# Running sums of the mLSTM gates: float32 products replaced by bfloat16 products of a three-part split

**Trace summary.** One profiled execution on the slowest core, in us unless ns is written; L12 is line 12 of the kernel. 1 busy time (PEld: TensorE's weight loads), 2 busy tenths in 40 slices (PEclk: granted clock), 3 DMA queues, 4 the chain that ended last, 5 costly groups with the idle time before them and its releaser, 6 DMA issues.

```text
span 1574.8 us, 30018 instructions; the slowest of 8 cores (1569.2 to 1574.8 us)
## 1 busy us (share of the span) xinstructions
PE 1532.1 (97%) x9961; PEld 920.4 (58%) x9961; DVE 1174.3 (75%) x2276; ACT 808.1 (51%) x1626; POOL 405.2 (26%) x447
## 2 busy tenths in 40 slices
PE   6998999999999999999999999999999999999996
PEld 3566787886555555555555555555555555555553
DVE  4547776666898777878788755588887788878786
ACT  4437766557654443535476322345653444444676
POOL 3220030000523222212345200222421222222464
PEclk9999999999999999999999999999999999999998
DMA  9990000005701600800700520610600500800115
GB/s 147 189 216 2 2 2 1 2 2 82 115 7 22 100 1 2 121 1 1 108 1 1 68 41 1 96 26 1 92 10 1 86 16 1 120 1 1 42 45 129
DMA packets 51736, 74.86 MB, mean 48 GB/s; under 512 B 1408, under 2 KB 39808, under 8 KB 51584
## 3 DMA queue, kind: packets, MB, share of 16 engines
q0 software_dynamic: 37248, 55.61, 23.7%
q1 hardware_dynamic: 14336, 17.33, 4.4%
HBM read 120.16 MB, written 8.39 MB: 82 GB/s over the span
## 4 chain that ended last, share of the span: by engine, by line
PE 93%; DVE 2%; ACT 2%; issue 1%; DMA 1%; POOL 0%; DVEq 0%; ACTq 0%; POOLq 0%
PE B L337 92%; ACT SC L353 1%; PE B L341 1%; DMA RA<-l_w_in 1%; DVE CX L367 1%; DVE SC L367 1%; DVE SC L357 0%; DVE X L357 0%; ACT L353 0%; ACT B L353 0%; DVE X L367 0%; ACT RA L353 0%; DVE RA L357 0%; POOL X L374 0%; POOL RA L374 0%
## 5 line engine op out<-in xcount | busy, mean ns | idle before, releaser
L337 PE MATMUL B<-CX,RA 128*128 128x413 bf16 (+3 forms) x5760 | 987.7, 324 | 8.2 <-DVE SC L367 3.5
L337 PEld LDWEIGHTS B<-CX,RA 128*128 128x128 bf16 x5760 | 559.0, 98 | 384.7 <-issue 17.8
L367 DVE SCALAR_TENSOR_TENSOR SC<-B,vecs,SC 128x411 f32<-128x411 f32 (+1 forms) x880 | 551.9, 643 | 78.2 <-ACT SC L353 40.5
L353 ACT ACTIVATE SC<-B,vecs 128x411 f32<-128x411 f32 (+2 forms) x448 | 308.8, 693 | 420.0 <-PE B L337 416.9
L357 POOL TENSOR_TENSOR SC<-SC 128x411 bf16<-128x411 bf16 (+8 forms) x339 | 322.7, 955 | 691.7 <-ACT SC L353 382.6
L337 PE MATMUL B<-SC,RA 128*128 128x411 bf16 (+3 forms) x2372 | 425.2, 328 | 0.0
L357 DVE TENSOR_TENSOR X<-X,B 128x411 f32<-128x411 f32 (+3 forms) x436 | 250.4, 582 | 107.0 <-PE B L337 102.5
L337 PEld LDWEIGHTS B<-SC,RA 128*128 128x128 bf16 x2372 | 230.5, 98 | 162.7 <-issue 0.7
L353 ACT ACTIVATE SC<-SC 128x411 bf16<-128x411 f32 (+9 forms) x485 | 195.8, 417 | 51.9 <-DVE SC L367 40.4
L353 ACT ACTIVATE SC<-B 128x512 bf16<-128x512 f32 (+8 forms) x128 | 67.3, 526 | 156.8 <-PE B L337 152.4
L353 ACT ACTIVATE SC<-X 128x411 bf16<-128x411 f32 (+7 forms) x168 | 95.8, 589 | 47.4 <-DVE X L357 28.5
(11 more groups left out here) (73 smaller groups left out, 684.3 us busy)
## 6 DMA issues: line engine op xcount, KB each, us to landing
RA<-l_w_up POOLq DMA_DIRECT2D x10, 1536.0 KB, 20.0
RA<-l_w_down POOLq DMA_DIRECT2D x5, 1536.0 KB, 32.1
RA<-l_w_in POOLq DMA_DIRECT2D x7, 1024.0 KB, 17.3
X<-xm SPq DMA_DIRECT2D x7, 1024.0 KB, 17.7
RA<-l_w_up POOLq DMA_DIRECT2D x4, 1280.0 KB, 17.6
RA<-l_w_in POOLq DMA_DIRECT2D x2, 2048.0 KB, 37.3
X<-xp POOLq DMA_DIRECT2D x7, 512.0 KB, 12.6
y<-X SPq DMA_DIRECT2D x2, 1644.0 KB, 9.0
```

What stands on the lines that cost most here:

```text
L337: P.add("pe", lambda e: e.matmul(out, lhsT=lhsT, rhs=rhs, start=start, stop=stop), reads, writes, cost=cost or max(0.026, free(out) / 2400.0))
L353: P.add("act", lambda e: e.activation(out=out, in_=in_, func=func, **kw), reads, writes, cost=cost, table=table, glue=glue)
L367: P.add("dve", lambda e: e.scalar_tensor_tensor(out=out, in0=in0, scalar=scalar, in1=in1, op0=op0, op1=op1), reads, writes, cost=0.16 + 0. ...
```

**Timings so far.**

| what | value |
|---|---|
| median of 3 runs | 1576.34 us (1574.6 to 1576.41) |
| profiled execution: time, span of its slowest core | 1576.36 us, 1574.8 us |
| TensorE busy | 1532.1 us, 97% of the span |
| VectorE busy | 1174.3 us, 75% |
| ScalarE busy | 808.1 us, 51% |
| float32 products of 4 columns (pre-pass and mixer), records | 132 |
| chain that ended last | PE 93%, DVE 2%, ACT 2% |

**Task.**

```python
log_i = proj[..., i3:i4] + bg[:MLSTM_HEADS]
log_f = jax.nn.log_sigmoid(proj[..., i4:] + bg[MLSTM_HEADS:])
...
def step(carry, xs):
    C, n, m = carry
    qb, kb, vb, li, lf = xs
    b = jnp.cumsum(lf, axis=-1)
    logD = b[..., :, None] - b[..., None, :] + li[..., None, :]
    ...
    bL = b[..., -1]
    logw = bL[..., None] - b + li
    ...
    decay = jnp.exp(bL + m - m_new)
    C_new = decay[..., None, None] * C + jnp.einsum('bhs,bhsd,bhsv->bhdv', w, kb, vb)
```

**Modification.**

`G` splits each logarithm into three bfloat16 parts that add up to it (`split3`: a cast, a subtraction, a cast, a subtraction, all on VectorE). `CS` multiplies the 12 columns of the parts by the triangle in bfloat16 (`maskc`, already there for the causal mask) and by a bfloat16 square of ones; a reduction on VectorE adds the three parts of each of the 8 sums into `cb3` in SBUF, and `A` is made from `cb3` instead of PSUM. The float32 triangle and its own late load are gone; the remaining two float32 constants still serve the pre-pass. Columns of PSUM bank 7 move up by 16.

```diff
-        tri = cf[:, 0:128]
-        trir = cf[:, 128:256]
-        ones_f = cf[:, 256:384]
+        trir = cf[:, 0:128]
+        ones_f = cf[:, 128:256]
         ident = cb[:, 0:128]
         maskc = cb[:, 128:256]
+        onesb = cb[:, 256:384]
...
-        DMA("sp", cf[:, 128:384], cf_d[:, 128:384], [], ["cf"], "cf")
+        DMA("sp", cf[:], cf_d, [], ["cf"], "cf")
...
+        MEMSET("dve", onesb, 1.0, ["ones"])
...
-        DMA("sp", cf[:, 0:128], cf_d[:, 0:128], ["xt4"], ["cft"], "cft")
...
+        def split3(dst, src, rk, wk):
+            CP(dst[:, 0:4], src, [rk], [wk])
+            TT(rem, src, dst[:, 0:4], ALU.subtract, [rk, wk], ["rem"])
+            CP(dst[:, 4:8], rem, ["rem"], [wk])
+            TT(dst[:, 8:12], rem, dst[:, 4:8], ALU.subtract, ["rem", wk], [wk])
...
+            split3(sm["l3"], sm["l4"], "l4%d" % cp, "l3%d" % cp)
...
-            MM(banks[7][:, 264:268], tri, sm["l4"], True, True, ["cft", "l4%d" % cp], ["B7"])
-            MM(banks[7][:, 268:272], ones_f, sm["l4"], True, True, ["cf", "l4%d" % cp], ["B7"])
-            TT(A[:, 0:4], sm["gl"][:, 0:4], banks[7][:, 264:268], ALU.add, ["gl%d" % cp, "B7"], ["A%d" % cp])
-            TS(A[:, 4:8], banks[7][:, 264:268], -1.0, ALU.mult, ["B7"], ["A%d" % cp], s2=-LNS, op1=ALU.add)
-            TS(A[:, 8:12], banks[7][:, 268:272], -1.0, ALU.mult, ["B7"], ["A%d" % cp])
+            src = banks[7][:, 264:288].rearrange("p (g t h) -> p g h t", t=3, h=4)
+            dst = cb3.rearrange("p (g h) -> p g h", h=4)
+            MM(banks[7][:, 264:276], maskc, sm["l3"], True, True, ["cbm", "l3%d" % cp], ["B7"])
+            MM(banks[7][:, 276:288], onesb, sm["l3"], True, True, ["ones", "l3%d" % cp], ["B7"])
+            P.add("dve", lambda e: e.tensor_reduce(out=dst, in_=src, axis=mybir.AxisListType.X, op=ALU.add), ["B7"], ["cb3"], cost=0.17)
+            TT(A[:, 0:4], sm["gl"][:, 0:4], cb3[:, 0:4], ALU.add, ["gl%d" % cp, "cb3"], ["A%d" % cp])
+            TS(A[:, 4:8], cb3[:, 0:4], -1.0, ALU.mult, ["cb3"], ["A%d" % cp], s2=-LNS, op1=ALU.add)
+            TS(A[:, 8:12], cb3[:, 4:8], -1.0, ALU.mult, ["cb3"], ["A%d" % cp])
```

More of the change, by code:

```diff
@@ L298, in build_program @@
     vec_d = dt_in("vec", [128, NV])
-    cf_d = dt_in("cf", [128, 384])
+    cf_d = dt_in("cf", [128, 256])
     cb_d = dt_in("cb", [128, 128])
@@ L320, in build_program @@
         vec = sb("vecs", [128, NV], F32)
-        cf = sb("cfs", [128, 384], F32)
-        cb = sb("cbs", [128, 256], BF16)
+        cf = sb("cfs", [128, 256], F32)
+        cb = sb("cbs", [128, 384], BF16)
         invd_bf = sb("invd_bf", [128, 128], BF16)
@@ L444, in build_program @@
         n_bf = bm.b(4)
-        small = [dict(gl=bm.f(8), e4=bm.f(4), l4=bm.f(4), A=bm.f(12), E=bm.f(12), eb=bm.b(4), ssr=bm.f(4)) for _ in range(2)]
+        small = [dict(gl=bm.f(8), e4=bm.f(4), l4=bm.f(4), A=bm.f(12), E=bm.f(12), l3=bm.b(12), eb=bm.b(4), ssr=bm.f(4)) for _ in range(2)]
         dab = bm.f(4)
@@ L450, in build_program @@
         lacc = bm.f(4)
+        rem = bm.f(4)
+        cb3 = bm.f(8)
         rq = bm.b(NPC)
@@ L762, in NUM @@
             for h in range(4):
-                o = banks[7][:, 272 + h:273 + h]
+                o = banks[7][:, 288 + h:289 + h]
                 MM(o, SmT[cp][:, h * 128:(h + 1) * 128], small[cp]["eb"][:, h:h + 1], True, False, ["SmT%d" % cp, "eb%d" % cp], ["B7"])
@@ L770, in SSQ @@
             sm = small[cp]
-            TT(dab, banks[7][:, 272:276], sm["E"][:, 4:8], ALU.mult, ["B7", "E%d" % cp], ["dab"])
+            TT(dab, banks[7][:, 288:292], sm["E"][:, 4:8], ALU.mult, ["B7", "E%d" % cp], ["dab"])
             STT(dab, dab, -1.0, dab, ALU.mult, ALU.max, ["dab"], ["dab"])
@@ L818, in NN @@
             for h in range(4):
-                MM(banks[7][:, 276 + h:277 + h], kwt[cp][:, h * 128:(h + 1) * 128], small[cp]["eb"][:, h:h + 1], True, True,
+                MM(banks[7][:, 292 + h:293 + h], kwt[cp][:, h * 128:(h + 1) * 128], small[cp]["eb"][:, h:h + 1], True, True,
                    ["kw%d" % cp, "eb%d" % cp], ["B7"])
@@ L825, in NU_ @@
             TT(n_f, n_f, small[cp]["E"][:, 8:12], ALU.mult, ["nf", "E%d" % cp], ["nf"])
-            TT(n_f, n_f, banks[7][:, 276:280], ALU.add, ["nf", "B7"], ["nf"])
+            TT(n_f, n_f, banks[7][:, 292:296], ALU.add, ["nf", "B7"], ["nf"])
             CP(n_bf, n_f, ["nf"], ["nbf"])
@@ L1335, in make_consts @@
     trir = (s[:, None] > s[None, :]).astype(np.float32)
-    cf = np.concatenate([tri, trir, np.ones((128, 128), np.float32)], axis=1)
+    cf = np.concatenate([trir, np.ones((128, 128), np.float32)], axis=1)
     return np.ascontiguousarray(cf), tri
```

**Forecast.** The prediction took TensorE to set the token mixer's pace. From 1576.3 us it took 4.5 for cheaper products and added 1.2 for the start and later waits: 1573.0 us, between 1569.3 and 1577.3.

**After the run.** New time over old: 1.0017, so close to no change.

The change made the kernel slower by 0.17%: 1578.72 us (median of 20 runs) against 1576.32 us, ratio of the times 1.0017, 95% interval 1.001 to 1.0024.

The account below looks back on a forecast made before the run.

Parts of the forecast that it names:

- the float32 products: Token mixer, TensorE: bfloat16 products instead of two float32 ones free 0.22 to 0.32 us per chunk, say 4.5 us over 17 chunks.
- added VectorE work: Token mixer: four split operations and one reduction per chunk, 0.8 us per chunk, 14 us in all, mostly hidden.
- VectorE's share: Token mixer: the added operations lift VectorE's busy share from about 70% to 77%.
- the start: Chunk 0 of the mixer: nothing hides the split's chain, so about 0.8 us falls on the path once.
- the rest of the program, the FFN above all, is unchanged: Outside the token mixer, above all in the FFN, the change was taken to alter nothing.
- the sum: Whole kernel: 1576.3 less 4.5 gained plus 1.2 lost gives 1573.0 us.
- later waits: Token mixer: some waits after chunk 0, which with the start's 0.8 us take 1.2 us off the gain.
- The slower case: Mixer: list scheduler makes TensorE wait for VectorE's evictions some 0.5 us per chunk, about 1580 us; chance of slower 0.14.

**Why the prediction was wrong.**

It forecast 1573.0 us, a gain of 0.2%; the kernel took 1578.72 us, 0.17% more than before and above the range of 1569.3 to 1577.3. The main cause is the order of the instructions: the program's list scheduler answered the changed operations with another order of the whole mixer and of the hand-over to the FFN. The old work put into the new order, with nothing added to VectorE, took 1584.99 us, 0.62% more than the kernel before; the new work put into the old order took 1573.4 us, 0.13% less. Which of the changed operations made the scheduler choose another order was not separated.

- That the float32 products cost 0.22 to 0.32 us per chunk too much, 4.5 us in all, was right: a pair held TensorE for 0.37 us before (0.28 where its two products stood apart, in 4 chunks of 17) and for 0.05 to 0.06 after, 5.0 us in all.
- That some 14 us of added VectorE work would mostly hide was right too. With the split and the reduction added to the kernel before, in its own order and with nothing reading them, the time was 1576.76 against 1575.65 us, ratio 1.0006 (0.9995 to 1.0016). That VectorE's share would rise from 70% to 77% was a slip, since 14 us are 5 points of the mixer's 288 us; on core 1 it rose from 66.7% to 69.6%.
- That the start would cost about 0.8 us on the path, at chunk 0 alone, was only half of it. With the new work in the old order TensorE waited 0.79 us for the split at chunk 0, and 1.15 us more at chunk 1. That kernel was 2.35 us behind the kernel before at chunk 1, got 4.35 us back in the other 15 chunks, and lost 1.2 us at the hand-over. So it gained less than the 5.0 us of the products: 2.2 us by the times, 0.8 us from the end of the pre-pass in the one profiled execution.
- The step that failed is "the rest of the program, the FFN above all, is unchanged", and with it the sum, which added and took away durations in an order that was held fixed. The FFN from its third tile on did stay as it was; the order in front of it did not. What the sum takes off the gain for the start and later waits, 1.2 us, came to 7.4 us (5.0 us of gain ended as 2.4 us of loss), and the order made up 0.30%, 4.7 us, of that.
- Part of it is the hand-over. Between the numerators of the last chunk and the third FFN tile the changed kernel lost 2.6 us without one instruction there being new. The scheduler had put residual and norm operations of 0.64 to 0.68 us between the five small steps of the last chunk's denominator (2.95 us instead of 1.3), the chunk's transposes ended 4.9 us later than before, 3.8 us of them lost behind the numerators, TensorE idled 2.64 us, and the granted clock fell to 0.50 on all eight cores, so that 64 matmuls took 9.66 us instead of 7.15. With those steps and ScalarE's after them kept together, and the scheduling otherwise as in the changed kernel, the time fell from ratio 1.0017 to 1.0004.
- The slower case that was named, a rearrangement by the list scheduler that gives about 1580 us, is what happened; it had been given a chance of 0.14. It had been put as 0.5 us of waiting in every chunk, and it came in lumps: TensorE's waits in the mixer add up to 12.2 us on one core instead of 8.0, in 21 waits instead of 18, and the rest is the one hand-over. The mixer's part is the larger one: from chunk 1 to chunk 16 the new work gained 4.35 us on the kernel before in the old order and lost 0.34 us in the new, a price of 4.7 us, of which the better start of the new order (0.71 us behind at chunk 1 instead of 2.35) gives back 1.6. Which single moves in the mixer cost this was not taken apart.

**What to carry to other kernels.**

Where the order of a program comes from a scheduler, a change of a few operations and costs can change the order of everything behind it; cross the two (new work in old order, old work in new order) before a verdict on the work. Look then at the hand-overs between stages: a chain of small dependent operations that a greedy list scheduler may fill up with long ones is worth keeping together, above all where TensorE has run out of other work. In a chain of tiny VectorE operations count start to start, not busy time.

**What was not expected of the hardware.**

In the changed kernel TensorE stood idle for 1.00, 0.64, 0.23 and 2.64 us within 9 us (core 1), and the granted clock fell to 0.50 on all eight cores, for 3.4 or 6.8 us; the output projection then took 2.5 us more (9.66 instead of 7.15), about as much as the longest of the waits. With the last chunk's steps kept together the wait before the output projection was 0.94 us, and the half clock came on four cores of eight. With the new work in the old order it came on five, and on one of these (core 1) the waits just before were 0.55 and 0.78 us. Five VectorE operations of 128x4 elements, each of which needs the one before it, take 0.27 to 0.29 us each from start to start, though each is busy for only 0.15 to 0.18 us.
